# Attention between two projections: rounded products spread maxima and masks, a softmax divided at its result, norms in steps

**Profiler page.** The page is one execution under the profiler, slowest core; times in us unless marked ns, Lnnn a source line. Parts: engine busy times, 40 slices in busy tenths (PEclk is TensorE's granted clock), DMA queues, the critical chain, the costliest instruction groups (busy, mean ns, idle before and its releaser), DMA issues.

```text
span 3113.3 us, 44839 instructions
## 1 busy us (share of the span) xinstructions
PE 2983.2 (96%) x17640; PEld 2568.1 (82%) x17640; DVE 2108.9 (68%) x2510; ACT 1498.7 (48%) x1934; POOL 143.4 (5%) x109
## 2 busy tenths in 40 slices
PE   7799999998799999999999879999999999999998
PEld 2478888975689998998997868999987888887876
DVE  6887765556655664665567899754555545898987
ACT  6722222434655544444454423744443444777775
POOL 0000000000000000000000366000000000000000
PEclk9999999999999999999999999999999999999999
DMA  9768877530054555556555334465544665999996
GB/s 374 251 223 288 282 261 242 178 108 28 29 175 149 181 184 192 186 178 197 180 187 163 122 109 136 146 199 177 189 144 150 189 189 166 313 341 347 339 348 239
DMA packets 425403, 628.70 MB, mean 202 GB/s; under 512 B 13169, under 2 KB 234369, under 8 KB 424865
## 3 DMA queue, kind: packets, MB, share of 16 engines
q1 hardware_dynamic: 423504, 615.57, 59.8%
q0 software_dynamic: 1744, 10.98, 0.9%
HBM read 624.40 MB, written 2.10 MB: 201 GB/s over the span
## 4 chain that ended last, share of the span: by engine, by line
PE 85%; DVE 10%; issue 2%; ACT 1%; POOL 1%; DMA 1%; SPq 0%; DVEq 0%; ACTq 0%; POOLq 0%
PE acc L2376 11%; PE acc L2373 11%; PE acc L2374 11%; PE acc L2334 11%; PE acc L2335 11%; PE acc L2337 11%; PE acc L2354 2%; PE acc L2355 2%; PE acc L2357 2%; DVE w_lo L382 1%; DVE w_lo L379 1%; PE acc L2547 1%; PE acc L2754 1%; PE acc L2752 1%; PE acc L2751 1%
## 5 line engine op out<-in xcount | busy, mean ns | idle before, releaser
L364 ACT ACTIVATE w_hi<-w_raw 128x1024 fp32r<-128x1024 f32 x521 | 552.1, 1060 | 782.5 <-PE acc L2337 285.4
L382 DVE TENSOR_TENSOR w_lo<-w_raw,w_hi 128x1024 fp32r<-128x1024 f32 x521 | 649.6, 1247 | 360.2 <-ACT w_hi L366 357.7
L379 DVE TENSOR_TENSOR w_lo<-w_raw,w_hi 128x1024 fp32r<-128x1024 f32 x521 | 641.3, 1231 | 363.7 <-ACT w_hi L364 361.1
L2334 PE MATMUL acc<-h_hi,w_hi 128*128 128x256 f32 (+1 forms) x3008 | 793.9, 298 | 22.4 <-ACT w_hi L364 10.4
L366 ACT ACTIVATE w_hi<-w_raw 128x1024 fp32r<-128x1024 f32 x521 | 549.7, 1055 | 543.6 <-PE acc L2337 304.6
L2335 PE MATMUL acc<-h_lo,w_hi 128*128 128x256 f32 (+1 forms) x3008 | 787.1, 295 | 0.0
L2334 PEld LDWEIGHTS acc<-h_hi,w_hi 128*128 128x128 f32 x3008 | 585.5, 195 | 44.3 <-issue 33.7
L2335 PEld LDWEIGHTS acc<-h_lo,w_hi 128*128 128x128 f32 x3008 | 585.8, 195 | 12.2 <-issue 1.7
L2337 PE MATMUL acc<-h_hi,w_lo 128*128 128x256 f32 (+1 forms) x3008 | 453.2, 294 | 19.8 <-DVE w_lo L379 19.8
L2337 PEld LDWEIGHTS acc<-h_hi,w_lo 128*128 128x128 f32 x3008 | 406.2, 193 | 31.2 <-DVE w_lo L379 21.2
L2373 PE MATMUL acc<-w_hi,h_hi 128*128 128x512 f32 x896 | 354.0, 395 | 3.4 <-issue 3.4
(11 more groups left out here) (490 smaller groups left out, 2985.9 us busy)
## 6 DMA issues: line engine op xcount, KB each, us to landing
w_raw<-in_w_in SPq DMA_DIRECT2D x116, 1024.0 KB, 5.2
w_raw<-in_w_mod SPq DMA_DIRECT2D x96, 1024.0 KB, 5.6
w_raw<-in_w_up SPq DMA_DIRECT2D x176, 512.0 KB, 4.3
w_raw<-in_w_e_gate SPq DMA_DIRECT2D x128, 512.0 KB, 5.8
w_raw<-in_w_e_up SPq DMA_DIRECT2D x128, 512.0 KB, 7.3
w_raw<-in_w_e_down SPq DMA_DIRECT2D x64, 1024.0 KB, 7.1
w_raw<-in_w_down SPq DMA_DIRECT2D x44, 1024.0 KB, 5.1
w_raw<-in_w_out SPq DMA_DIRECT2D x32, 1024.0 KB, 5.1
```

The costliest lines, as they stand in the source:

```text
L364: act.activation(WHI[:, par, HALVES[0]], RAW[:, r, HALVES[0]], ACT.Copy).then_inc(hi_first, 1)
L379: dve.tensor_tensor(WLO[:, par, h0], RAW[:, r, h0], WHI[:, par, h0].bitcast(F32), ALU.subtract)\
L382: dve.tensor_tensor(WLO[:, par, h1], RAW[:, r, h1], WHI[:, par, h1].bitcast(F32), ALU.subtract)\
L2334: pe.matmul(out, WHI[:, par, k, w], hi(kt), start=first, stop=False)
```

**Timings so far.**

- median of 3 executions: 3114.71 us (3112.88 to 3119.03)
- profiled execution: 3115.13 us, span 3113.3 us
- TensorE (PE) busy: 2983.2 us, 96% of the span
- VectorE (DVE) busy: 2108.9 us, 68%
- ScalarE (ACT) busy: 1498.7 us, 48%
- chain of waits that ended last: PE 85%, DVE 10%, issue 2%, ACT 1%

**Task.**

```python
w_intra = exp(d_log - m_t)                       # causal, forward and backward
s = einsum('bhld,bhsd->bhls', q, k) * w_intra
h = num / maximum(abs(den), exp(-m_t))
m_out = rmsnorm(h_forward + h_backward, g) * sigmoid(o)

p1 = softmax(q1 @ k1.T / 8);  p2 = softmax(q2 @ k2.T / 8)
d_out = rmsnorm((p1 - lam * p2) @ v, g) * 0.8    # lam_init = 0.2

x = x + ga1 * rmsnorm(concat(m_out, d_out) @ w_out, g_post_mix)
```

**Patch.** Masks and an identity are copied once into rounded constants (`CSTR`), and the negative maxima are split into a rounded part and a rest (`NEGMH`, `NEGML`), so that the spreading products take `fp32r`. The queries of the `d_` heads carry the factor 1/8; the maximum comes out negated; the first probability is left undivided, the second is scaled by `-lam * sum1 / sum2`, and the division by `sum1` is in the copy of the result (`DREC`). Squares of the result are summed step by step. The second `m_` norm is cut into steps between the steps of the `d_` pipeline, and its mix follows the pipeline. The first `d_` scores stand ahead of the last `m_` values. Eight idle products go. The last norm and the transposes go by halves, each chunk of the mixed tensor is converted when it is there, and the transposes of `x` and two of four scale rows stand beside the first slots of the projection. `x` is loaded into another place.

```diff
-        DSQ = at("d_osq", [P, TT, HEADS, P], A0)
+        DSQ = at("d_osq", [P, 2, P], B0 + 12 * KB)
         RT1 = at("rope_1", [P, 2, T], A0 + 56 * KB)
         RT2 = at("rope_2", [P, 2, T], A0 + 58 * KB)
 
-        HHI = at("h_hi", [P, KT, T], A0, F32R)
-        HLO = at("h_lo", [P, KT, T], A0 + 16 * KB, F32R)
+        HPAIR = at("h_pair", [P, KT, 2, T], A0, F32R)
+        HHI, HLO = HPAIR[:, :, 0], HPAIR[:, :, 1]
...
-        XF = at("x_features", [P, KT, T], A0 + 48 * KB)
+        XF = at("x_features", [P, KT, T], B0 + 16 * KB)
...
+        CSTR = at("consts_rounded", [P, N_CONST], small_at, F32R)
...
+        NEGMH = at("neg_max_hi", [HEADS, 2, T], small_at - 4 * KB, F32R)
...
+        NEGML = at("neg_max_lo", [HEADS, 2, T], small_at, F32R)
...
+        DREC = small("d_reciprocals", [P, 2 * HEADS + 1, 2])
...
         def m_transposed(half):
 
-            return (4 if half else 2) * NB
+            return (0 if half else 2) * NB
...
-            pool.wait_ge(sem("mixm_done"), 2)
+            pool.wait_ge(sem("m_pv"), 2 * HEADS)
             pool.dma_start(XF[:], A["xT"].rearrange("p (k t) -> p k t", k=KT)).then_inc(sem("x2_in"), 16)
...
-            feed(act, to_hi, G["dq"], copy_out(lambda b: DQ[:, 4 * b:4 * b + 4], False))
+            feed(act, to_hi, G["dq"], copy_out(lambda b: DQ[:, 4 * b:4 * b + 4], False, scale=0.125))
...
-            num_copy(HEADS - 1)
...
-                    last = act.activation(DE[:, par, c], bank(2 * par + c), ACT.Exp, scale=0.125,
+                    last = act.activation(DE[:, par, c], bank(2 * par + c), ACT.Exp,
...
-                act.activation(DO[:, u % 2, u // 2, :], bank(6 + u % 2, 128), ACT.Copy).then_inc(sem("d_oc"), 1)
+                act.activation(DO[:, u % 2, u // 2, :], bank(6 + u % 2, 128), ACT.Identity, scale=DREC[:, u, 0:1])\
+                   .then_inc(sem("d_oc"), 1)
 
             U = 2 * HEADS
             for u in range(U + 3):
                 if u < U:
                     d_exp(u)
                 if u == 0:
+                    num_copy(HEADS - 1)
+                if u == 8:
                     m_root(1)
+                if u == U - 1:
+                    act.activation(DREC[:, U, 1:2], DREC[:, 0, 0:1], ACT.Sqrt)
                 if u >= 3:
                     d_copy_o(u - 3)
...
+            act.wait_ge(sem("t_var"), 3)
+            act.activation(STAT[:, 0:16], STAT[:, 0:16], ACT.Sqrt).then_inc(sem("t_root"), 1)
+            for ch in range(4):
+                if ch < 2:
+                    act.wait_ge(sem("mixm_done"), ch + 1)
+                else:
+                    act.wait_ge(sem("d_ot"), 2)
+                    act.wait_ge(sem("mixd_done"), ch - 1)
+                act.activation(HHI[:, 4 * ch:4 * ch + 4], MIX[:, 4 * ch:4 * ch + 4], ACT.Copy).then_inc(hhi_ready, 1)
             scale_rows(0, 0)
             scale_rows(0, 1)
-            rows_in(0)
-            rows_in(1)
-            act.wait_ge(sem("t_var"), 3)
-            act.activation(STAT[:, 0:16], STAT[:, 0:16], ACT.Sqrt).then_inc(sem("t_root"), 1)
-            scale_rows(0, 2)
-            scale_rows(0, 3)
-            rows_in(2)
-
-            act.wait_ge(sem("mixd_done"), 1)
-            for ch in range(4):
-                act.activation(HHI[:, 4 * ch:4 * ch + 4], MIX[:, 4 * ch:4 * ch + 4], ACT.Copy).then_inc(hhi_ready, 1)
-            def row_squares(c):
-
+
+            def row_squares(slot_):
+
+                if slot_ == 1:
+                    scale_rows(0, 2)
+                    scale_rows(0, 3)
+                c = slot_ - 1
                 if 0 <= c < 4:
-                    if c == 3:
-                        rows_in(3)
+                    rows_in(c)
                     act.wait_ge(sem("xt_in"), c + 1)
                     if c:
                         act.wait_ge(sem("xt_sq"), c)
...
-            dve.tensor_scalar(LAM[:, 5:6], LAM[:, 4:5], 0.2, None, ALU.add)
+            dve.tensor_scalar(LAM[:, 5:6], LAM[:, 4:5], 0.2, -1.0, ALU.add, ALU.mult)
...
+            dve.tensor_copy(CSTR[:, C_REV:C_REV + P], CST[:, C_ID:C_ID + P])
+            dve.tensor_copy(CSTR[:, C_MF:C_MF + 2 * P], CST[:, C_MF:C_MF + 2 * P])
+            st(dve.tensor_copy(NEGMH[:], NEGM[:]))
+            dve.tensor_tensor(NEGML[:], NEGM[:], NEGMH[:].bitcast(F32), ALU.subtract).then_inc(sem("rounded"), 1)
...
-            def m_norm(half):
-
-                dve.wait_ge(sem("m_num"), 8 * (half + 1))
-                if half:
-                    dve.wait_ge(sem("m_t"), 1)
-                st(dve.scalar_tensor_tensor(STAT[:, 16:32], ST16, -1.0, ST16, ALU.mult, ALU.max))
+            def m_norm(half, step):
+
                 den = STAT[:, 16:32].rearrange("p (d u h) -> p d u h", d=2, u=2)
-                st(dve.tensor_tensor(den, den, EMT[:, :, :, 4 * half:4 * half + 4], ALU.max))
-                st(dve.reciprocal(STAT[:, 16:32], STAT[:, 16:32]))
-                for d in range(2):
+                var8 = STAT[:, 16:24]
+                if step == 0:
+                    dve.wait_ge(sem("m_num"), 8 * (half + 1))
+                    st(dve.scalar_tensor_tensor(STAT[:, 16:32], ST16, -1.0, ST16, ALU.mult, ALU.max))
+                    st(dve.tensor_tensor(den, den, EMT[:, :, :, 4 * half:4 * half + 4], ALU.max))
+                    st(dve.reciprocal(STAT[:, 16:32], STAT[:, 16:32]))
+                if step == 1 or step == 2:
+                    if half and step == 1:
+                        dve.wait_ge(sem("m_t"), 1)
+                    d = step - 1
                     last = dve.tensor_tensor((MH, MSQ)[d][:], NUM[:, d],
                                              den[:, d].unsqueeze(3).broadcast_to([P, TT, 4, P]), ALU.mult)
-                st(last)
-                st(dve.tensor_tensor(MH[:], MH[:], MSQ[:], ALU.add))
-                st(dve.tensor_tensor(MSQ[:], MH[:], MH[:], ALU.mult))
-                var8 = STAT[:, 16:24]
-                st(dve.reduce_sum(var8.rearrange("p (u h) -> p u h", u=2), MSQ[:], axis=AX.X))
-
-                st(dve.tensor_scalar(var8, var8, 4.0 / P, 4.0 * EPS, ALU.mult, ALU.add))
-                dve.reciprocal(var8, var8).then_inc(sem("t_var"), 1)
-                dve.wait_ge(sem("t_root"), half + 1)
-                rs = var8.rearrange("p (u h) -> p u h", u=2).unsqueeze(3).broadcast_to([P, TT, 4, P])
-                dve.tensor_tensor(MH[:], MH[:], rs, ALU.mult).then_inc(sem("m_h"), 1)
-                dve.wait_ge(sem("m_h"), half + 1)
+                    if d:
+                        st(last)
+                if step == 3:
+                    st(dve.tensor_tensor(MH[:], MH[:], MSQ[:], ALU.add))
+                if step == 4:
+                    st(dve.tensor_tensor(MSQ[:], MH[:], MH[:], ALU.mult))
+                if step == 5:
+                    st(dve.reduce_sum(var8.rearrange("p (u h) -> p u h", u=2), MSQ[:], axis=AX.X))
+                    st(dve.tensor_scalar(var8, var8, 4.0 / P, 4.0 * EPS, ALU.mult, ALU.add))
+                    dve.reciprocal(var8, var8).then_inc(sem("t_var"), 1)
+                if step == 6:
+                    dve.wait_ge(sem("t_root"), half + 1)
+                    rs = var8.rearrange("p (u h) -> p u h", u=2).unsqueeze(3).broadcast_to([P, TT, 4, P])
+                    dve.tensor_tensor(MH[:], MH[:], rs, ALU.mult).then_inc(sem("m_h"), 1)
+                    dve.wait_ge(sem("m_h"), half + 1)
...
-                st(dve.reduce_max(s8[:, 0:2], PS[:, par * 1024:par * 1024 + 1024].rearrange("p (c k) -> p c k", c=2),
-                                  axis=AX.X))
-                dve.tensor_scalar(s8[:, 2:4], s8[:, 0:2], -0.125, None, ALU.mult).then_inc(sem("d_nm"), 1)
+                dve.reduce_max(s8[:, 2:4], PS[:, par * 1024:par * 1024 + 1024].rearrange("p (c k) -> p c k", c=2),
+                               axis=AX.X, negate=True).then_inc(sem("d_nm"), 1)
 
             def d_prob(u):
                 par = u % 2
                 s8 = STAT[:, 32 + 8 * par:40 + 8 * par]
                 dve.wait_ge(sem("d_e"), u + 1)
-                st(dve.reciprocal(s8[:, 6:8], s8[:, 4:6]))
-                st(dve.tensor_scalar(s8[:, 7:8], s8[:, 7:8], LAM[:, 5:6], None, ALU.mult))
-                st(dve.tensor_scalar(DE[:, par, 1], DE[:, par, 1], s8[:, 7:8], None, ALU.mult))
+                st(dve.reciprocal(DREC[:, u], s8[:, 4:6]))
+                st(dve.scalar_tensor_tensor(s8[:, 6:7], DREC[:, u, 1:2], s8[:, 4:5], LAM[:, 5:6], ALU.mult, ALU.mult))
                 if u >= 2:
                     dve.wait_ge(sem("d_t"), u - 1)
-                dve.scalar_tensor_tensor(DP[:, par], DE[:, par, 0], s8[:, 6:7], DE[:, par, 1],
-                                         ALU.mult, ALU.subtract).then_inc(sem("d_p"), 1)
+                dve.scalar_tensor_tensor(DP[:, par], DE[:, par, 1], s8[:, 6:7], DE[:, par, 0],
+                                         ALU.mult, ALU.add).then_inc(sem("d_p"), 1)
+
+            def d_square(u):
+
+                dve.wait_ge(sem("d_oc"), u + 1)
+                if u >= 2:
```

(109 more changed lines are left out.)

**Predicted.** The prediction took three successive stages to be bound differently: heads by TensorE's chain, softmax by VectorE, then whole-tensor operations, a table load and turns before the projection. 15 + 9 + 13 - 4 = 33 us gave 3082 us, between 3072 and 3096.

**Effect.** The edit saved 0.6% of the run time.

The changed kernel takes 3099.21 us, median of 4 runs (3095.88 to 3101.81); the kernel before, beside it, 3116.87 us (3112.88 to 3121.27). The ratio is 0.994 (95% interval 0.9926 to 0.9954): faster by 0.6%, or 17.7 us, where 33 us were forecast. The predicted range, 3072 to 3096 us, does not hold it.

The account below looks back on a forecast made before the run.

Parts of the forecast that it names:

- the work moved beside the projection: Row turns and scales come back beside the output projection, where TensorE is busy throughout: 4 us more.
- Heads with gates: First stage, heads with gates and maxima, chain of waits on TensorE: net 15 us less.
- Spreading the maxima and adding the mask: In the heads with gates, from 1.68 to some 0.57 us by rounded products; 1.1 us off 16 times, near 18 us.
- The wait for VectorE's first norm: In the heads with gates, VectorE's first norm becomes the wait of one head, estimated at 3 us.
- Softmax heads: Second stage, two-sum softmax heads to the last probability at 810.5 us, bound by VectorE: ends 9 us earlier.
- 0.33 us per step: In the softmax heads, scaling and a small product go, a 128-column square comes: 0.33 us less, 16 times.
- The large pieces of the norm: Second norm, spread into the softmax loop and behind it: its time on VectorE moves and stays.
- From the last probability to the projection: Third stage, 22.6 us up to the projection's first product at 833.0 us: 9 to 10 us by halves and chunks, 13 less.
- The feared fall of the clock: TensorE's clock falls to half in the softmax loop and at the projection's start; loss passes gain by 8 us: 3122 us; slower 0.03.

**Why the forecast was right in three stages and wrong in the fourth.**

**The main cause of the measured outcome.** The attention's end came 38.6 us earlier (first product of the output projection at 794.4 and not 833.0 us), and the projection then took 111.4 us and not 89.8 us. The longer projection comes from an order on ScalarE. The transposes of the rows of `x` had moved behind slots 1 to 4 of the projection. ScalarE's copy of each chunk, with its squares, stood in its queue directly ahead of the conversion of the next slot's weights. It couldn't start before TensorE had finished the current slot and the transposes; the conversion stood behind it; TensorE then waited 3.58 us, four times, 14.3 us in all. With the copy and squares put one slot later in ScalarE's order, and nothing else changed, the kernel took 3084.43 us and the projection 92.8 us; with the transposes put one slot earlier on TensorE instead, 3083.01 us and 92.8 us. The changed kernel took 3099.21 us.

The Trainium skill, in "TensorE: Matmul & The Clock Gate", section "Architectural detail: the array is 16× 32×32, not 1× 128×128", says that ScalarE's and VectorE's queues are strictly first in, first out. The trace agrees: the conversion at 810.68 us started only when the copy and squares ahead of it were done, and it waited for nothing else; with the copy one slot later the same conversion ran at 804.23 us, while TensorE was in the slot before (803.45 to 809.81 us).

**The step that failed.** The forecast charged the work moved beside the projection with TensorE's time alone: "row turns and scales come back beside the projection, where TensorE is busy throughout: 4 us more". The projection took 21.6 us more. As a price of TensorE's work the 4 us were good: sixteen products that spread scales take 1.8 us and three more row chunks 0.9 us each, 4.5 us together. Without the waits the projection takes 92.8 us, 3.0 us more than before; it also no longer starts at the lower clock, as it did in the kernel before, where its first eight 512-column products took 0.43 us each in place of 0.23. What it left out is that moved work has a consumer, and where that consumer sits in its engine's queue. Before the change the one chunk transposed beside the projection was transposed behind slot 0 (840.4 us) and read by ScalarE behind the conversion of slot 3 (847.7 us); so the kernel before showed a distance without a wait, and the change reduced it to none. The row "TensorE busy 87.00 of 87.00 us" was true of the kernel before and was carried over to a kernel with another order.

**What else the waits cost.** Four slots took 43.7 us (801.69 to 845.39 us) against 25.4 us with the copy later (803.45 to 828.84 us), 18.3 us more. The 14.3 us of waits are most of it. Two of the slots had a granted clock of 0.84 and 0.87 and took 1.5 us longer than the two at 1.00, 3.0 us together; 1.0 us is left over.

**Heads with gates: 15 us forecast, 15.5 us measured, partly by luck.** Spreading the maxima and adding the mask was to fall from 1.68 to 0.57 us; it fell to 0.97 us, since two rounded products over 8 partitions take 0.66 us and the mask 0.32 us, where 0.22 us for each 512 columns had been assumed. That is 0.71 us saved 16 times, 11.4 us and not 18. The wait for VectorE's first norm was set at 3 us; in its window, 702.7 to 714.0 us, TensorE was busy 10.41 of 11.3 us, so it is 0.9 us. That makes 10.5 us, of which 1.1 us go back because the first softmax scores now stand in this stage. Most of the rest goes with the granted clock, 0.95 over the stage in place of 0.87, which the forecast had not counted. The 28 value products of a head take 3.1 us on the chain; in the kernel before they took 4.5, 4.8, 4.6 and, for the last two heads together, 8.0 us, and in the changed kernel 5.05 us once. By these rows I estimate 4.3 us from the clock in the value products alone; some 2 us are left over. The terms were off in both directions and the sum held.

**Softmax heads: 9 us forecast, 8.3 us measured.** A step without a piece of the norm takes 2.59 us (779.68 less 777.09), or 2.74 where TensorE's scores come a little late, in place of 3.09: better than the 0.33 us per step that was forecast. The large pieces of the norm stay on the chain, as forecast. What the forecast left out are three rows named ACT_TABLE_LOAD on ScalarE, where it goes from exponentials to a square root and back:

```profile
761.95 1.28 ACT L834 ACT_TABLE_LOAD   x1
764.21 1.28 ACT L863 ACT_TABLE_LOAD   x1
783.35 1.28 ACT L891 ACT_TABLE_LOAD   x1
```

The copy of a result stands behind each on ScalarE, and VectorE waits for that copy ahead of the next probability, 3.4 us in total in this stage:

```profile
DVE d_osq L1672 <- ACT d_out L877: 3.4, 3, 2.0
```

The longest of these waits, 2.0 us, is behind the third load, which a small square root at the last step moves ahead of need: it still lies on the chain. In the kernel before, the two loads of this stage fell into the norm ahead of the loop, and the third stood behind the last probability.

**From the last probability to the projection: 13 us forecast, 14.8 us measured.** Splitting the last norm, the transposes and the conversion leaves 7.8 us of 22.6, where 9 to 10 us had been counted. The table load that stood here is part of the saving, and it is the one that now costs 2.0 us in the stage ahead.

**The feared fall of the clock**, the forecast's way to a slower kernel, was to come in the softmax loop and at the start of the projection, from less work per step. It did not: 1.00 in both, against 0.98 in the inner part of the loop before. A fall came in the second and third slow slot of the projection, and only together with the waits: both kernels without them show 1.00 over all 92.8 us.

**What to carry to other kernels.**

When work is moved to run beside a stage, follow it to the engine that reads its outcome, and see what stands behind that reader in the reader's queue. If the reader waits for something that the busy engine does after step n, and what the busy engine needs for step n+1 stands behind the reader, the two engines take turns. Put the producer one step earlier or the reader one step later, behind the conversion: here the reader later gave back 14.8 us and the producer earlier 16.2 us, without removing any work.

**What was not expected of the hardware.**

A rounded product over 8 partitions of weights and 512 columns did not reach the rate of the projection's: the pair took 0.66 us on the chain (0.33 us each), while 512-column products of 128 partitions follow each other in 0.23 us. Why is open; each pair also has a change of kind of product around it, which no run took apart.

In the kernel before, the granted clock fell to 0.79 in a stretch in which TensorE was busy from end to end with small `f32` products, behind a stretch with a pause (5.80 of 8.00 us busy). In each row below, the stretch and its length come first, then the busy time of TensorE, and the third number from the end is the granted clock:

```profile
733.00:741.00 8.00, 5.80 (x23) 3.20 (x22) 2.52 (x5) 1.69 (x7) 0.00 (x0) 1.00 0.00 0
741.00:749.00 8.00, 8.00 (x58) 7.83 (x57) 2.45 (x2) 2.96 (x11) 0.00 (x0) 0.79 0.00 0
```

A pause is not needed for that, though. Earlier in the same kernel the clock fell to 0.64 behind a stretch at 1.00 in which the profile shows no idle time:

```profile
688.00:693.30 5.30, 5.30 (x21) 2.92 (x20) 1.26 (x2) 2.06 (x7) 0.00 (x0) 1.00 0.00 0
693.30:698.00 4.70, 4.70 (x30) 4.70 (x29) 1.22 (x1) 2.06 (x7) 0.00 (x0) 0.64 0.00 0
```

In the changed kernel, with rounded spreading products, the stretch that answers to it stayed at 1.00:

```profile
682.00:702.70 20.70, 20.70 (x131) 16.63 (x130) 7.38 (x7) 11.75 (x43) 0.00 (x0) 1.00 0.01 2
```

The clock has two levels, 1.2 and 2.4 GHz, so 0.79 and 0.64 are stretches partly at the lower one. These low stretches lie under the value products of the heads, 28 to a head, but three heads of the kernel before (703.18, 711.39 and 719.60 us) had theirs at the full rate, 3.12 us each. What brings the clock down here is open: no run took apart the pause, the kind of product ahead and chance.
